# First mixture: own slots for an expert's first chunk and last block, and 2 MB input transfers

## What was changed

Input chunks get three slots of 2 MB: one for the first step of every expert, the other two for odd and even steps within an expert. Output blocks get three slots of 1 MB: one for the last step of every expert, two for the other steps. A chunk is one transfer of 2 MB, whose rows are 16384 bytes long on each partition (8192 before); the weights lie in DRAM in that order. TensorE waits once for a whole chunk, and a chunk's slot is freed as a whole. The third chunk of the first expert is also loaded ahead of the mixture. The ring slots that the next stage fills first come free at other steps (`loop_free`). The arithmetic and its order stay the same.

```diff
@@ -563,16 +563,16 @@
         where = [i % RING for i in range(nu)] + [0, 2, 3] + [(1 + i) % 2 for i in range(nw - nu - 3)]
         where += [(2 + i) % RING for i in range(n1 - nw)]
         NS1 = 11 * NE1
-        fills = NS1 // 2
-        ring = Chunks(plan, slots1, s_ring, where, ends[2], (0, fills + 1, fills + 1, fills + 1))
+        fills = 5 * NE1
+        ring = Chunks(plan, slots1, s_ring, where, ends[2], (0, 0, 0, NE1 + 1))
         assert nu == ends[2]
-        IN1 = [[ringbuf[:, 2048 * k:2048 * k + 2048] for k in pair] for pair in ((2, 3), (4, 5))]
-        OUT1 = [ringbuf[:, 2048 * k:2048 * k + 2048] for k in (8, 6)]
-        in_sem = [(s_ring2[0], s_ring[1]), (s_ring2[1], s_ring[2])]
-        out_sem = [s_ring2[2], s_ring[3]]
+        IN1 = [ringbuf[:, SLOT * k:SLOT * k + SLOT] for k in (0, 2, 1)]
+        OUT1 = [ringbuf[:, 2048 * k:2048 * k + 2048] for k in (8, 6, 7)]
+        in_sem = [s_ring2[3], s_ring2[1], s_ring2[0]]
+        out_sem = [s_ring2[2], s_ring2[4], s_ring[3]]
         cleared = [plan[max(i for i in range(nu) if where[i] == k)][3] for k in range(RING)]
         at_entry = [max(v for s_, v in ring.value[0:nu] if s_ is s_ring[k]) for k in range(RING)]
         level = at_entry[0]
@@ -581,25 +581,41 @@
         def step_of(s):
             return s // 11, s % 11
-        def in_there(s, x):
-            return in_sem[s % 2][x], level + 16 * (s // 2 + 1)
+        def kind(s):
+            return s % 11 % 2 if s % 11 else 2
+        def fill(s):
+            e, f = step_of(s)
+            return 5 * e + (f - 1) // 2 + 1 if f else e + 1
+        def in_there(s):
+            return in_sem[kind(s)], level + 16 * fill(s)
+        def out_kind(s):
+            return s % 11 % 2 if s % 11 < 10 else 2
         def out_there(s):
-            return out_sem[s % 2], level + 16 * (s // 2 + 1)
-        def in_free(s, x):
-            if s < 2:
-                return cleared[(1, 2)[s]]
-            return inP.at((1, *step_of(s - 2), x))
+            e, f = step_of(s)
+            return out_sem[out_kind(s)], level + 16 * (5 * e + f // 2 + 1 if f < 10 else e + 1)
+        def in_free(s):
+            e, f = step_of(s)
+            if e == 0 and f < 3:
+                return cleared[(1, 2, 0)[f]]
+            return inP.at((1, *step_of(s - (11 if f == 0 else 3 if f < 3 else 2)), 1))
         def out_free(s):
-            if s < 2:
-                return cleared[3] if s else None
-            return dnP.at((1, *step_of(s - 2)))
-        loop_free = [cleared[0], inP.at((1, NE1 - 1, 9, 1)), inP.at((1, NE1 - 1, 10, 1)), dnP.at((1, NE1 - 1, 10))]
+            e, f = step_of(s)
+            if e == 0 and (f < 2 or f == 10):
+                return cleared[3] if f else None
+            return dnP.at((1, *step_of(s - (11 if f == 10 else 3 if f < 2 else 2))))
+        loop_free = [inP.at((1, NE1 - 1, 10, 1)), inP.at((1, NE1 - 1, 0, 1)), inP.at((1, NE1 - 1, 9, 1)), dnP.at((1, NE1 - 1, 10))]
         late = [[ar(24080 - (i + 1) * SLOT, SLOT)] for i in range(3)]
@@ -607,7 +623,7 @@
         late += [[slots1[where[n1 - RING + i]]] for i in range(RING)]
         late += [[ar(24080 - 4 * SLOT - HALF_SLOT, SLOT)], [XT[:, :], GB[:, :]]]
         last = [where[n1 - RING + i] for i in range(RING)]
-        filled = [level + 16 * fills] * 3 + [0] * 3
+        filled = [level + 16 * n for n in (NE1, fills, fills, fills, fills)] + [0]
         base = filled[0:4] + [max(n_ for s_, n_ in ring.value if s_ is s_ring[k]) for k in last] + filled[4:]
         ring2 = Halves(plan2, late, s_ring2[0:4] + [s_ring[k] for k in last] + s_ring2[4:], base)
...
@@ -1198,7 +1214,7 @@
             def up_half(e, f, x):
-                w3, n = IN1[(11 * e + f) % 2][x].rearrange("p (j n) -> p j n", j=8), CAPS[e]
+                w3, n = IN1[kind(11 * e + f)][:, 2048 * x:2048 * x + 2048].rearrange("p (j n) -> p j n", j=8), CAPS[e]
                 for t in (2 * x, 2 * x + 1):
                     for k in range(8):
                         for h_ in HALF:
@@ -1208,14 +1224,14 @@
             def up(e, f):
+                pe.wait_ge(*in_there(11 * e + f))
                 for x in range(2):
-                    pe.wait_ge(*in_there(11 * e + f, x))
                     up_half(e, f, x).then_inc(*inP.up((1, e, f, x)))
             def down_rows(e, f):
                 s, n = 11 * e + f, CAPS[e]
-                w3 = OUT1[s % 2].rearrange("p (k n) -> p k n", k=2)
+                w3 = OUT1[out_kind(s)].rearrange("p (k n) -> p k n", k=2)
                 for d in range(8):
                     for k in range(2):
                         for h_ in HALF:
@@ -1240,21 +1256,21 @@
                 with pe.register(f"hid{e}_{f0}") as hid, pe.register(f"in{e}_{f0}") as landed, pe.register(f"out{e}_{f0}") as out_landed:
                     pe.reg_mov(hid, hnD.at((1, e, f0 - 1))[1])
                     assert hnD.at((1, e, f0 - 1))[1] == read_before(e, f0 - 1)[1]
-                    pe.reg_mov(landed, in_there(s0, 0)[1])
+                    pe.reg_mov(landed, in_there(s0)[1])
                     pe.reg_mov(out_landed, out_there(s0 - 1)[1])
                     with pe.Fori(0, turns, 1):
                         for f in range(f0, f0 + 2):
                             s = 11 * e + f
+                            pe.wait_ge(in_sem[kind(s)], landed)
                             for x in range(2):
-                                pe.wait_ge(in_sem[s % 2][x], landed)
                                 up_half(e, f, x).then_inc(inP.sem, 1)
-                            if s % 2:
+                            if f % 2 == 0:
                                 pe.reg_add(landed, landed, 16)
                             pe.wait_ge(hnD.sem, hid)
                             pe.wait_ge(ytD.sem, hid)
-                            pe.wait_ge(out_sem[(s - 1) % 2], out_landed)
+                            pe.wait_ge(out_sem[out_kind(s - 1)], out_landed)
                             down_rows(e, f - 1).then_inc(dnP.sem, 1)
-                            if (s - 1) % 2:
+                            if f % 2 == 0:
                                 pe.reg_add(out_landed, out_landed, 16)
                             pe.reg_add(hid, hid, 1)
                 inP.looped([(1, e, f, x) for f in range(f0, f0 + 2 * turns) for x in range(2)])
@@ -3148,18 +3164,15 @@
             def load_in(who, s):
                 f = s % 11
-                for x in range(2):
-                    sp.wait_ge(*in_free(s, x))
-                    if s < 2 and x:
-                        sp.sem_inc(in_sem[s][1], 16)
-                    sp.dma_start(IN1[s % 2][x], dr["ein"][who, f, x].rearrange("o p n -> (o p) n")).then_inc(in_sem[s % 2][x], 16)
+                sp.wait_ge(*in_free(s))
+                sp.dma_start(IN1[kind(s)], dr["ein"][who, f].rearrange("o p n -> (o p) n")).then_inc(in_sem[kind(s)], 16)
             def load_out(who, s):
                 if out_free(s):
                     sp.wait_ge(*out_free(s))
-                if s == 1:
-                    sp.sem_inc(out_sem[1], 16)
-                sp.dma_start(OUT1[s % 2], dr["eout"][who, s % 11].rearrange("o p n -> (o p) n")).then_inc(out_sem[s % 2], 16)
+                if s == 10:
+                    sp.sem_inc(out_sem[2], 16)
+                sp.dma_start(OUT1[out_kind(s)], dr["eout"][who, s % 11].rearrange("o p n -> (o p) n")).then_inc(out_sem[out_kind(s)], 16)
             def gains(k, dst):
                 sp.dma_start(dst, dr["gb"][k]).then_inc(s_g, 16)
@@ -3192,7 +3205,7 @@
                 for dst, src in ring2.parts(i):
                     sp.dma_start(dst, src).then_inc(ring2.sem(i), 16)
-            for k in range(3):
+            for k in range(5):
                 sp.sem_inc(s_ring2[k], level)
             sp.dma_start(CST[:, 0:128], dr["cst"][:, 0:128]).then_inc(s_i, 16)
             sp.dma_start(mem, dr["mem"].rearrange("a (t p) d -> p (a t) d", p=128)).then_inc(s_m, 16)
@@ -3210,6 +3223,7 @@
                     load_in(expert_at(0), 0)
                     load_out(expert_at(0), 0)
                     load_in(expert_at(0), 1)
+                    load_in(expert_at(0), 2)
                     load_out(expert_at(0), 1)
                 normed(st)
                 gains(k + 1, gains_of("n%d" % (k + 1)))
@@ -3218,7 +3232,7 @@
                 who = expert_at(e)
                 for f in range(11):
                     s = 11 * e + f
-                    if s >= 2:
+                    if s >= 3:
                         load_in(who, s)
                     if s >= 3:
                         load_out(who if f else before_, s - 1)
@@ -3319,6 +3333,7 @@
     A["fov"] = cols(fo, [r(1536, 2048)])
     A["fov2"] = cols(fo, [r(2048, 2304)])
     A["ein"] = np.stack([np.stack([cols(w, [g[0:256], g[256:512]]) for g in pairs(DFF)]) for w in I["w_exp_in"][0]])
+    A["ein"] = np.ascontiguousarray(A["ein"].transpose(0, 1, 3, 2, 4)).reshape(NE1, 11, 128, SLOT)
     A["eout"] = np.stack([rowsk(w, 2) for w in I["w_exp_out"][0]])
```

(2 more changed lines are left out.)

## What the kernel has to compute

```python
gate, up = split(x_tokens @ w_exp_in[e])       # (n, 1024) @ (1024, 2 x 2816)
y = (silu(gate) * up) @ w_exp_out[e]           # (n, 2816) @ (2816, 1024)
out[tokens] += weight * y                      # n <= CAPS = (80, 84, 60, 76, 64, 72, 68, 72)
```

## The kernel as it stood

| what | value |
|---|---|
| median of 3 runs (lowest to highest) | 1902.05 us (1901.29 to 1904.02) |
| profiled execution: time, span | 1906.2 us, 1904.3 us |
| TensorE busy (PE), share of the span | 1734.4 us, 91% |
| first product L1205: matmuls, busy | 11264, 389.6 us |
| second product L1223: matmuls, busy | 5632, 204.7 us |
| L1205 starts, first and last | 538.9 and 1218.6 us |
| L1223 starts, first and last | 554.4 and 1224.4 us |
| loads of in_ein: count, size, issue to landing | 176, 1024 KB, 10.0 us |
| loads of in_eout: count, size, issue to landing | 88, 1024 KB, 10.5 us |

### Its profile

The page is one execution under the profiler, slowest core; times in us unless marked ns, Lnnn a source line. Parts: engine busy times, 40 slices in busy tenths (PEclk is TensorE's granted clock), DMA queues, the critical chain, the costliest instruction groups (busy, mean ns, idle before and its releaser), DMA issues.

```text
span 1904.3 us, 53307 instructions
## 1 busy us (share of the span) xinstructions
PE 1734.4 (91%) x24496; PEld 1359.5 (71%) x24496; DVE 587.4 (31%) x1402; ACT 242.8 (13%) x625; POOL 159.9 (8%) x307
## 2 busy tenths in 40 slices
PE   8999999999989998898989988799989999989775
PEld 7758886467479998797888878787657778643331
DVE  2641000133332221222121212346764344232223
ACT  2321000022111000000000000022133112110000
POOL 0000000010003800000000000064520000000000
PEclk9999999999899999999999999999989999999988
DMA  8225444242359999999999999932211029589996
GB/s 325 91 89 199 153 157 141 93 166 89 133 216 422 409 422 381 415 402 405 396 388 422 385 422 402 410 102 78 68 55 38 33 78 381 206 326 429 429 429 276
DMA packets 66398, 498.10 MB, mean 262 GB/s; under 512 B 7480, under 2 KB 16208, under 8 KB 17488
## 3 DMA queue, kind: packets, MB, share of 16 engines
q1 hardware_dynamic: 56128, 490.12, 64.0%
q10 hardware_dynamic: 10128, 5.97, 1.1%
HBM read 495.00 MB, written 1.05 MB: 260 GB/s over the span
## 4 chain that ended last, share of the span: by engine, by line
PE 75%; DMA 16%; DVE 4%; issue 3%; ACT 1%; ACTq 1%; SPq 0%; DVEq 0%
PE pb L1205 13%; PE pb L825 11%; DMA ringbuf<-in_eout 9%; PE pb L1223 8%; PE pb L834 7%; PE pb L830 5%; PE pb L898 4%; PE pb L1083 3%; DMA cst<-in_e2in 2%; PE pb L1451 2%; DMA ringbuf<-in_e2in 2%; PE pb L1717 2%; PE pb L1428 2%; PE pb L1439 2%; PE pb L1381 1%
## 5 line engine op out<-in xcount | busy, mean ns | idle before, releaser
L1205 PE MATMUL pb<-arena,ringbuf 128*64 128x72 f32 (+6 forms) x11264 | 389.6, 229 | 35.8 <-issue 22.4
L1205 PEld LDWEIGHTS pb<-arena,ringbuf 128*64 128x64 f32 x11264 | 373.8, 138 | 51.8 <-issue 31.1
L1779 DVE TENSOR_TENSOR arena<-arena,pb 128x256 f32<-128x256 f32 (+15 forms) x290 | 112.0, 409 | 739.5 <-ACT arena L2794 352.3
L1223 PE MATMUL pb<-arena,ringbuf 128*64 128x72 f32 (+6 forms) x5632 | 204.7, 230 | 21.8 <-DMA ringbuf<-in_eout 10.2
L1223 PEld LDWEIGHTS pb<-arena,ringbuf 128*64 128x64 f32 x5632 | 194.3, 140 | 25.4 <-issue 25.1
L825 PE MATMUL pb<-XT,ringbuf 128*128 128x256 f32 (+2 forms) x1104 | 202.1, 346 | 0.8 <-ACT XT L2602 0.8
L825 PEld LDWEIGHTS pb<-XT,ringbuf 128*128 128x128 f32 (+1 forms) x1104 | 180.5, 192 | 22.1 <-issue 2.1
L2602 ACT ACTIVATE arena<-pb 128x256 f32<-128x256 f32 (+8 forms) x156 | 65.2, 440 | 354.9 <-PE pb L1132 62.4
L834 PE MATMUL pb<-arena 64*64 64x64 f32 (+9 forms) x664 | 104.3, 321 | 6.3 <-DVE Y L1779 3.9
L2794 ACT ACTIVATE arena<-pb 128x144 f32<-128x144 f32 (+6 forms) x88 | 25.7, 292 | 599.5 <-PE pb L1205 599.5
L834 PEld LDWEIGHTS pb<-arena 64*64 64x64 f32 (+8 forms) x664 | 52.9, 152 | 54.6 <-issue 37.2
(11 more groups left out here) (413 smaller groups left out, 1854.2 us busy)
## 6 DMA issues: line engine op xcount, KB each, us to landing
ringbuf<-in_ein SPq DMA_DIRECT2D x176, 1024.0 KB, 10.0
ringbuf<-in_eout SPq DMA_DIRECT2D x88, 1024.0 KB, 10.5
arena<-in_e2in SPq DMA_DIRECT2D x13, 2048.0 KB, 26.4
ringbuf<-in_e2in SPq DMA_DIRECT2D x12, 2048.0 KB, 34.9
ringbuf<-in_fin SPq DMA_DIRECT2D x11, 2048.0 KB, 8.3
ringbuf<-in_e2out SPq DMA_DIRECT2D x8, 2048.0 KB, 30.9
ringbuf<-in_wo SPq DMA_DIRECT2D x6, 2048.0 KB, 8.2
arena<-in_e2out SPq DMA_DIRECT2D x6, 2048.0 KB, 33.3
```

Of the source, the lines that this page charges most:

```text
L1205: ins = pe.matmul(UP[(11 * e + f) % 2][h_, t * n:(t + 1) * n], w3[:, k, (t % 2) * 128 + h_.start:(t % 2) * 128 + h_.stop], XG[e][:, k, :], ...
L1223: ins = pe.matmul(PB[d // 4][h_, (d % 4) * n:(d % 4 + 1) * n], w3[:, k, o:o + 64], HID[e][s % 2][:, k, :], start=k == 0, stop=k == 1)
L1779: return v.tensor_tensor(o, a, b, op)
```

## Timing with the edit

Slower: a run takes 0.83% more time than it did.

| kernel | median, us | lowest to highest | profiled execution, its span |
|---|---|---|---|
| before | 1902.05 | 1901.29 to 1904.02 | 1904.3 us |
| after | 1921.13 | 1917.29 to 1923.11 | 1919.3 us |

The ratio is 1.0083, with a 95% interval of 1.0063 to 1.0104: slower by 0.8%, where a gain of 22 us was forecast. In the kernel after, the first product stands at L1221, the second at L1239, the scatter at L850, the loads of input chunks at L3168 and of output blocks at L3175. The mixture runs from the first start of L1221 at 536.5 us to the last of L1239 at 1236.9, 700.4 us; before, from 538.9 to 1224.4, 685.5 us. So 14.9 us of the 15.0 us between the two spans lie in the mixture.

What follows compares the result with a forecast made beforehand. The first mixture was taken as a close balance of loads and TensorE's products. Six experts saving 4 us each give 24, taken as 22, close to 22.9 us of waits: 1880 us, range 1867 to 1893.

Steps and rivals of the forecast that it cites:

- The coarser wait for a whole chunk: First mixture, TensorE's wait for input chunks: costs only delay, since two chunks stay in flight; no us charged.
- 3 MB more in advance at a hand-over: First mixture, between experts: next first chunk and last block load early, about 7.4 us of transfer, more than a hand-over costs.
- The stage as a balance of loads and products: First mixture: loads at 398 GB/s take 86.9 us an expert; TensorE is busy 73.5 of 85 us; hand-overs break the balance.
- Longer rows should lift the rate slightly: First mixture's loads: two thirds of the bytes in 16384-byte packets, slightly above 398 GB/s; the second mixture reaches 428.
- The next stage's first load, issued later: After the first mixture: issued a little later, but covered by the scatter and the norm between; no us charged.
- The way to a slower kernel that was named: First mixture: instruction loads queue behind doubled packets, 32.6 us of pauses double, ending at 1912 us; chance of slower 0.07.

Runs made afterwards that it cites:

- its control: Own slots with half chunks, with steps 1 and 10 of each expert taken outside TensorE's loop, against the kernel before: 1919.03 us, ratio 1.0075.

## Review

### Why the prediction was wrong

The main cause of the 19 us is the whole chunk: with two slots of before left in place and only the chunk made one 2 MB transfer, the kernel took 1918.52 us beside 1903.50 for the kernel before, and TensorE's waits on chunks rose from 12.7 to 51.7 us, close to the 52.9 of the full change. The forecast was a gain of 22 us.

- **The coarser wait for a whole chunk was called a mere delay, since two chunks stay in flight, and entered the sum at nothing. This is the step that failed with the largest price.** It is true in the middle of an expert, where the DMA engines stay full. It fails at a hand-over, from one expert to the next, where the queue of loads runs out at about the time of the next load's issue. There a slot is freed at the end of a product instead of half way, and a product starts when all of a chunk has landed instead of half. At the hand-over from the third expert to the fourth, the chunk of the next expert's step 3, whose load waits for the product of its step 1, went out 26.2 us after all of the old expert's last chunk had landed, instead of 23.0, while the loads queued in between last about 24.9 (10 MB at 422 GB/s). What the loads fall short of 422 GB/s at all seven hand-overs grew from 25.0 to 37.4 us. With half chunks released late the kernel took 8.6 us more than with halves released one by one (1911.89 against 1903.31); with one transfer per chunk another 10.6 (1922.46, at rows of 8192 bytes).
- **3 MB more in advance at a hand-over, 7.4 us of transfer, should have saved 4 us in each of six experts, 22 us in all. This failed too: the gain was zero.** The own slots with half chunks took 1903.31 us, a ratio of 0.9992 (0.9975 to 1.0009) to the kernel before. The prediction counted slots, and should have asked which load is the first that can't be issued. Step 3's chunk waits for the product of step 1 with or without own slots. Ahead of that product the same loads can be issued in both kernels, up to chunk 2 and block 1, and they keep the DMA engines full either way until nearly the time of that product. The own slots issue them sooner, and then SyncE issues nothing for 20.2 us. That this wait is the limit is read from the traces and not shown by a time: a kernel that gave the third slot to step 3 as well was only 5.0 us faster than its control (1914.00 against 1919.03, with intervals that overlap), and there the block of step 2 stood in the queue instead. How much a slot order without either wait would bring stays open.
- **The stage as a balance of loads and products, with holes at the hand-overs: right.** The DMA engines were busy 0.98 of the mixture before and 0.94 after, and moved 397 and 386 GB/s. Within an expert the kernel after has a step every 7.4 us, which for 3 MB (3,145,728 bytes) is 425 GB/s: full. The prediction took about 85 us for an expert before; five of them, from one scatter to the next, took 84.9 to 86.9, 86.1 on average.
- **Longer rows should lift the rate slightly: right, but too small to matter.** In the third expert, where TensorE waits for every chunk, a step takes 7.38 us with the full change and 7.45 with the same kernel reading rows of 8192 bytes, 426 against 422 GB/s. The two kernels took 1921.13 and 1922.46 us, ratios of 1.0083 and 1.0094 with wide overlap. So most of the way from 398 to 428 GB/s that the prediction set side by side was holes, not row length. The Trainium skill, in "Perfetto Trace Analysis", section "DMA Optimizations", says that larger DMAs use the memory's bandwidth better, and gives its examples at a few KB; from rows of 8192 to rows of 16384 bytes these runs show 1%. The same section says that splitting DMAs into smaller chunks may let work start sooner where the DMA engines are generally idle. Here they are busy 0.98 of the time and splitting still paid 15 us or more (1903.50 against 1918.52 with the old slots, 1903.31 against 1922.46 with the new), since the loss lies at the hand-overs.
- **The next stage's first load, issued later, should be covered: right.** 14.9 of the 15.0 us between the two profiled executions lie in the mixture.
- **The way to a slower kernel that was named, longer instruction pauses behind longer rows, is not what happened.** The pauses on the two products that the profile marks as issue were 32.6 us before and 29.2 after. The time ended on that side by another road.

### What to carry to other kernels

On this evidence a slot more helps only if it lets the first blocked load in the queue go earlier: follow the issue order across the stall, find that load and what it waits for, and check that the new slot changes it. Joining two transfers doubles the grain of both waits, of the reader for the data and of the loader for the slot; where a ring runs dry, both delay the next load (at the hand-over looked at, the late release by 1.9 us and the joined transfer by another 1.5), and 1% more bytes a second do not make up for it. A change of two parts is best tried as its four combinations: here one part was worth nothing and the other all of the loss.

### What the runs showed that was not expected

A busy share near one hid the holes: in the 85 us from 880 to 965 of the kernel before, the DMA share is 0.98 at 398 GB/s. At the hand-over between 780 and 840 us, a slice of 1.5 us that moved 279 GB/s still counts as nine tenths busy, and one with 218 as eight; the bytes per slice, not the share, show what is missing. TensorE's waits on loads rose by 30.0 us, from 22.9 to 52.9, but the mixture grew by only 14.9, since the two products were busy 580.5 us (381.7 + 198.8) instead of 594.3 (389.6 + 204.7). A product of 128 matmuls cut in two by a short wait shows 2 x 2.08 us, the uncut one 3.95. In the window from 707 to 795 us the granted clock was 0.98 before and 1.00 after, so the clock may have its share; the two were not separated. And code outside a loop was dear: with half chunks and own slots, taking two steps per expert out of TensorE's loop raised its pauses from 37.3 to 54.0 us and the time from 1903.31 to 1919.03. Part of the price lies at the hand-overs, where the loads fell short by 34.6 us instead of 24.9.
